# Paged gathers by one indirect transfer per request, and index scores on 128 contraction rows, in a hybrid decoder step

### What is the reference?

```python
def _index_topk(qi, wi, ki, q_pos, k_pos, n_top):
    r = jax.nn.relu(jnp.einsum('bthd,bld->bthl', qi, ki).astype(jnp.float32) * (D_I ** -0.5))
    sc = jnp.einsum('bthl,bth->btl', r, wi.astype(jnp.float32) * (H_I ** -0.5))
    sc = jnp.where(k_pos[None, None, :] <= q_pos[None, :, None], sc, -jnp.inf)
    _, idx = lax.top_k(sc, n_top)
...
# prompt, in blocks of 128 queries
        idx, valid = _index_topk(qi_blk, wi_blk, ki, p_blk, pos, n_top)
        return _sparse_attend(q_blk, _gather_rows(kv_b, idx), valid)
...
# decoding: 8 requests, 32 pages each, found through page_table
    ki_all = jnp.concatenate([c_dsa_ik[page_table].reshape(Bd, P, D_I), ki.astype(c_dsa_ik.dtype)], axis=1)
    idx, valid = _index_topk(qi, wi, ki_all, pos, kpos, n_top)
    ...
    yb = _sparse_attend(qb, kv_sel, valid)
```

### What was edited?

The page numbers are turned once, at the start, into a table `block_of` that holds for partition p and request b the quarter page that the partition takes (page p // 4, quarter p % 4, 32 positions). GpSimd then loads a request's index keys (1 MB) or its key and value rows (4 MB) by one indirect transfer each; the decoding index has two such buffers for a request instead of six for 8 pages. A turned pair of key columns is the stationary operand of one multiplication of 128 rows by 16 columns, whose 16 columns are the 8 heads' queries twice, once in the upper 64 rows and once in the lower, with zeros in the other rows. The prompt's index scores go head by head, the blocks inside; GpSimd copies a head's queries into one half of a 128-row tile whose other half is zero, and TensorE multiplies 128 rows by 128 rows. The layout of positions changes, so the order of ties in the decoding selection is counted in another way; the 26 halving steps stay.

```diff
+        landed = {name: ctx.enter_context(nc.semaphore(name)) for name in ("gathered0", "gathered1")}
...
+        def gather(eng, dst, cache, b):
+
+            n = cache.shape[0] * cache.shape[1] * 4
+            src = cache.rearrange("l n (a k) d -> (l n a) (k d)", a=4) if len(cache.shape) == 4 else \
+                cache.rearrange("l n (a k) c v d -> (l n a) (k c v d)", a=4)
+            return eng.indirect_dma_start(out=dst, out_offset=None, in_=src,
+                                          in_offset=bass.IndirectOffsetOnAxis(ap=block_of[:, b:b + 1], axis=0),
+                                          bounds_check=n - 1, oob_is_err=False)
+
+        def all_landed(eng, n):
+
+            nums = sorted(s.num for s in landed.values())
+            for q in range(2):
+                eng.wait_ge(S(f"gathered{q}"), 16 * ((n + 1 - q) // 2))
+            eng.dma_reset(range(nums[0], nums[-1] + 1))
...
         def index_prompt(qT, kiT, wi, pen, bg):
-            jobs = [(b, h) for b in range(2, NT) for h in range(H)]
+            jobs = [(b, h) for h in range(H) for b in range(2, NT)]
             NB = NT - 2
...
+                qz = [eq, junk]
+
                 @block.gpsimd
                 def _(pool):
+                    def query(h):
+                        if h >= 2:
+                            pool.wait_ge(S("ix_mm"), (h - 1) * NB)
+                        pool.tensor_copy(qz[h % 2][head_rows(h), :], qT[head_rows(h), h // 2, 0:SEQ]) \
+                            .then_inc(S("ix_qz"), 1)
+                        pool.wait_ge(S("ix_qz"), h + 3)
+
+                    for i in range(2):
+                        pool.memset(qz[i][head_rows(1 - i), :], 0.0).then_inc(S("ix_qz"), 1)
+                    query(0)
+                    query(1)
+                    for h in range(H):
+                        W_.upto("pool", pool, B0 * (h + 1) * NB // J)
+                        if h + 2 < H:
+                            query(h + 2)
                     W_.end("pool", pool)
 
                 def sc(j, w):
@@ -1011,11 +1089,12 @@
                         w = (b + 1) * P
                         if j >= 2:
                             pe.wait_ge(S("ix_relu"), j - 1)
-                        s = slice(64 * (h % 2), 64 * (h % 2) + 64)
+                        if b == 2:
+                            pe.wait_ge(S("ix_qz"), h + 3)
                         for i in range(0, w, 512):
                             n = min(512, w - i)
-                            ins = pe.matmul(sc(j, SEQ)[:, i:i + n], qT[s, h // 2, b * P:(b + 1) * P],
-                                            kiT[s, i:i + n], start=True, stop=True)
+                            ins = pe.matmul(sc(j, SEQ)[:, i:i + n], qz[h % 2][:, b * P:(b + 1) * P],
+                                            kiT[:, i:i + n], start=True, stop=True)
                         ins.then_inc(S("ix_mm"), 1)
...
-            R = 6
+            R = 2
...
-                kp = [sb(c, f"kp{i}", [P, IG, DH]) for i in range(R)]
+                kp = [sb(c, f"kp{i}", [P, NPG, DH]) for i in range(R)]
                 kpT = sb(c, "kpT", [P, 512])
                 kne = sb(c, "kne", [P, DB, DH])
-                qT = sb(c, "qiTd", [P, DB, H])
...
+                        eng.wait_ge(S("id_zero"), 2)
                         with nc.allow_non_contiguous_dma("the decoding queries, turned"):
                             for e in range(2):
                                 for b in range(DB):
-                                    eng.dma_start(qT[64 * e:64 * e + 64, b, :],
+                                    eng.dma_start(qT[64 * e:64 * e + 64, b, e * H:(e + 1) * H],
                                                   z[l, b, QI:QI + W].rearrange("(h d) -> d h", d=DH)) \
                                         .then_inc(S("id_c"), 16)
-                        eng.wait_ge(S("id_zero"), 1)
                         eng.dma_start(kne[0:1, :, :], z[l, :, KI:KI + DH].rearrange("(o b) d -> o b d", o=1)) \
                             .then_inc(S("id_kn"), 16)
-                    if k < len(groups) - 1:
-                        b, g = groups[k]
-                        if k >= R:
-                            eng.wait_ge(S("id_turn"), k - R + 1)
-                        if k % 2 == 0:
-                            numbers[:] = pages(eng, k * IG, 2 * IG)
-                        for i, v in enumerate(numbers[k % 2 * IG:k % 2 * IG + IG]):
-                            eng.dma_start(kp[k % R][:, i, :], io["cache_dsa_idx_k"][l, v]).then_inc(S(f"id_k{k % R}"), 16)
...
                     if 0 <= G < len(groups):
                         b, g = groups[G]
                         eng.wait_ge(S("id_tout"), G + 1)
-                        if b >= 1 and g == 0:
-                            eng.wait_ge(S("id_sc"), 2 * b)
+                        if b >= 2 and g == 0:
+                            eng.wait_ge(S("id_sc"), b - 1)
                         if b < 0:
-                            eng.wait_ge(S("id_sc"), 2 * DB)
-                        for i in range(IG):
-                            s_ = slice(64 * (i % 2), 64 * (i % 2) + 64)
-
-                            q = (g * IG + i) // 2 * H
-                            ins = eng.matmul(PS[:, 5 + i % 2, q:q + H], kpT[s_, (i // 2) * P:(i // 2 + 1) * P],
-                                             qT[s_, b if b >= 0 else i, :], start=True, stop=True)
+                            eng.wait_ge(S("id_sc"), DB - 1)
+                        flat = qT[:, :, :].rearrange("p b e -> p (b e)")
+                        for i in range(0, IG, 2):
+                            q = (g * IG + i) * H
+                            w = qT[:, b, :] if b >= 0 else \
+                                flat[:, 2 * H * i:2 * H * i + 6 * H].rearrange("p (a e) -> p a e", a=2)[:, :, 0:H]
+                            ins = eng.matmul(PS[:, 5 + b % 2 if b >= 0 else 5, q:q + 2 * H],
+                                             kpT[:, (i // 2) * P:(i // 2 + 1) * P], w, start=True, stop=True)
                         ins.then_inc(S("id_mm"), 1)
...
-                            eng.wait_ge(S(f"id_k{G % R}"), 16 * IG * (G // R + 1))
-                            src = kp[G % R]
+                            eng.wait_ge(S(f"gathered{b % R}"), 16 * (b // R + 1))
+                            src = kp[b % R][:, g * IG:(g + 1) * IG, :]
...
                 def pool(eng, k):
+                    for b in range(DB):
+                        if k != (0 if b < R else NIG * b - 1):
+                            continue
+                        if b >= R:
+                            eng.wait_ge(S("id_turn"), NIG * (b - R + 1))
+                        gather(eng, kp[b % R][:, :, :].rearrange("p k d -> p (k d)"), io["cache_dsa_idx_k"], b) \
+                            .then_inc(S(f"gathered{b % R}"), 16)
+                        eng.wait_ge(S(f"gathered{b % R}"), 16 * (b // R + 1))
                     if k == B0 - 1:
...
                         dv.wait_ge(S("id_mm"), (b + 1) * NIG)
-                        for e in range(2):
-                            src = PS[:, 5 + e, 0:NPG // 2 * H].rearrange("p (g h) -> p g h", h=H)
-                            d = tmp[:, :, :].rearrange("p (g e) h -> p e g h", e=2)[:, e]
-                            dv.scalar_tensor_tensor(out=d, in0=src, scalar=0.0,
-                                                    in1=wb[:, b, :].unsqueeze(1).to_broadcast([P, NPG // 2, H]),
-                                                    op0=ALU.max, op1=ALU.mult).then_inc(S("id_sc"), 1)
-                        dv.wait_ge(S("id_sc"), 2 * b + 2)
+                        dv.scalar_tensor_tensor(out=tmp[:, :, :],
+                                                in0=PS[:, 5 + b % 2, 0:NPG * H].rearrange("p (g h) -> p g h", h=H),
+                                                scalar=0.0, in1=wb[:, b, :].unsqueeze(1).to_broadcast([P, NPG, H]),
+                                                op0=ALU.max, op1=ALU.mult).then_inc(S("id_sc"), 1)
+                        dv.wait_ge(S("id_sc"), b + 1)
                         link(dv, dv.tensor_reduce(sc[:, b, 0:NPG], tmp[:, :, :], AX, ALU.add))
...
                 def load(eng, i):
                     if i >= 2:
                         eng.wait_ge(S("dd_av"), i - 1)
-                    for g in range(0, NPG, 16):
-                        for p, v in enumerate(pages(eng, bs[i] * NPG + g, 16)):
-                            eng.dma_start(kv[i % 2][:, g + p, :], io["cache_dsa_kv"][l, v].rearrange("p a n d -> p (a n d)")) \
-                                .then_inc(S(f"dd_kv{i % 2}"), 16)
+                    gather(eng, kv[i % 2][:, :, :].rearrange("p k e -> p (k e)"), io["cache_dsa_kv"], bs[i]) \
+                        .then_inc(S(f"gathered{i % 2}"), 16)
 
                 def load_new(eng, i):
-                    eng.dma_start(kvn[i % 2][0:1, :], z[l, bs[i]:bs[i] + 1, KB:KB + 256]).then_inc(S(f"dd_kv{i % 2}"), 16)
+                    if i >= 2:
```

(90 more changed lines are left out.)

1 line of the change is left out of this document (added).

### What did one profiled run look like?

The page is one execution under the profiler, slowest core; times in us unless marked ns, Lnnn a source line. Parts: engine busy times, 40 slices in busy tenths (PEclk is TensorE's granted clock), DMA queues, the critical chain, the costliest instruction groups (busy, mean ns, idle before and its releaser), DMA issues. The chain is left out here.

```text
span 6638.2 us, 61628 instructions
## 1 busy us (share of the span) xinstructions
PE 5244.2 (79%) x20264; PEld 3206.1 (48%) x20264; DVE 2472.6 (37%) x5049; ACT 1068.4 (16%) x2064; POOL 62.7 (1%) x80
## 2 busy tenths in 40 slices
PE   8766759882697689999987667598825977899989
PEld 3343414661365656664344434146613656566644
DVE  0287441728741111113112874417287411111131
ACT  0011200025132210000010112000251322100000
POOL 0000000000000000000000000000000000000000
PEclk9867779855797579999997677798557975799999
DMA  3167560120013122101121675511200131221010
GB/s 106 49 203 256 170 199 25 20 51 1 13 39 86 51 64 83 38 19 58 38 82 48 205 257 165 189 36 20 49 4 13 32 90 54 64 83 38 19 65 31
DMA packets 505100, 517.02 MB, mean 78 GB/s; under 512 B 232157, under 2 KB 318750, under 8 KB 504696
## 3 DMA queue, kind: packets, MB, share of 16 engines
q1 hardware_dynamic: 431048, 510.89, 24.3%
q10 hardware_dynamic: 73728, 2.13, 0.6%
HBM read 492.84 MB, written 25.17 MB: 78 GB/s over the span
## 5 line engine op out<-in xcount | busy, mean ns | idle before, releaser
L1727 PE MATMUL PS<-xT,wg 128*128 128x344 f32 x2304 | 695.0, 455 | 14.7 <-DMA Y<-in_w_a_dram 14.7
L1727 PEld LDWEIGHTS PS<-xT,wg 128*128 128x128 f32 x2304 | 440.3, 191 | 245.2 <-DMA Y<-in_w_a_dram 14.9
L317 PE MATMUL PS<-pf_w,xT 128*128 128x512 f32 (+3 forms) x1152 | 426.2, 522 | 9.8 <-DMA pf_w<-in_w_in_dram 9.8
L317 PE MATMUL PS<-pi_w,xT 128*128 128x128 f32 (+7 forms) x1440 | 311.4, 370 | 12.0 <-DMA pi_w<-in_w_in_dram 12.0
L1569 DVE SCALAR_TENSOR_TENSOR cv<-uT,cwT,cv 128x1024 f32<-128x1024 f32 x240 | 307.7, 1282 | 6.1
L317 PEld LDWEIGHTS PS<-pf_w,xT 128*128 128x128 f32 (+1 forms) x1152 | 198.4, 198 | 218.9 <-issue 208.8
L894 PE MATMUL PS<-vga,Pda 128*8 128x512 f32 x768 | 139.2, 812 | 161.4 <-DMA vga<-in_cache_fox_kv_dram 157.4
L317 PE MATMUL PS<-pu_w,xT 128*128 128x512 f32 (+1 forms) x576 | 256.5, 604 | 11.1 <-DMA pu_w<-in_w_in_dram 11.1
L317 PEld LDWEIGHTS PS<-pi_w,xT 128*128 128x128 f32 (+1 forms) x1440 | 214.0, 198 | 90.6 <-issue 67.4
L1825 PE MATMUL PS<-wo,mT 128*128 128x512 f32 (+1 forms) x576 | 247.9, 592 | 4.3 <-PEq L111 4.3
L493 PE MATMUL PS<-kT,fx_qz 128*128 128x512 f32 (+3 forms) x384 | 216.8, 687 | 42.0 <-DVE fx_nc L554 42.0
(11 more groups left out here) (428 smaller groups left out, 7769.9 us busy)
## 6 DMA issues: line engine op xcount, KB each, us to landing
kga<-in_cache_fox_kv_dram SPq DMA_DIRECT2D x384, 256.0 KB, 3.3
vga<-in_cache_fox_kv_dram SPq DMA_DIRECT2D x384, 256.0 KB, 4.3
kgb<-in_cache_fox_kv_dram SPq DMA_DIRECT2D x128, 256.0 KB, 3.2
vgb<-in_cache_fox_kv_dram SPq DMA_DIRECT2D x128, 256.0 KB, 4.3
kvb<-in_cache_dsa_kv_dram SPq DMA_DIRECT2D x256, 128.0 KB
wg<-in_w_in_dram SPq DMA_DIRECT2D x10, 2048.0 KB, 8.0
kp<-in_cache_dsa_idx_k_dram SPq DMA_DIRECT2D x512, 32.0 KB, 1.7
kva<-in_cache_dsa_kv_dram SPq DMA_DIRECT2D x128, 128.0 KB
```

The costliest lines, as they stand in the source:

```text
L317: ins = pe.matmul(PS[0:r, j % 4, 0:w], xT[:, k, cols(t)], wb[c % 2][:, k, 0:w], start=(k == 0), stop=(k == KT - 1))
L1727: ins = pe.matmul(PS[:, 2 * (j % 4), 0:TC], wg[q % 2][:, k, fs], xT[:, k, ts], start=(k == 0), stop=(k == KT - 1))
```

### How fast was the old version?

| | |
|---|---|
| median of 3 runs | 6617.61 us (6607.19 to 6625.59) |
| profiled execution, its own time | 6640.18 us |
| span of the profiled execution | 6638.2 us |
| TensorE busy, mean granted clock | 79% of the span, 0.808 |
| VectorE, ScalarE, GpSimd busy | 37%, 16%, 1% |
| DMA moved | 517.02 MB, mean 78 GB/s |

### What was expected?

The prediction took TensorE, at half clock, to bound the index stage. It summed 6618 - 140 (index stage) - 10 (convolution's stage) + 10 (table) = 6478 us, and predicted 6480 us, from 6380 to 6580.

### Faster or slower?

New time over old: 0.9832, so faster.

The changed kernel takes 6516.65 us (median of 3 runs, 6509.42 to 6516.73) against 6617.61 us: ratio 0.9832, with a 95% interval from 0.9808 to 0.9855, or 101 us less. The profiled execution took 6516.65 us, its span is 6515.0 us. The profiled execution before (6640.18 us) lay above its median, so the two traces differ by 123 us and not by 101.

What follows compares the result with a forecast made beforehand.

Steps and rivals of the forecast that it cites:

- TensorE is the bound of the index stage: Index stage: TensorE is the bound, busy all 40 us from 1460 to 1500 us, at half clock under 64-row work.
- 128 rows let the clock rise, seven chances in ten, 70 us a layer: Index stage: 128-row work lets TensorE's clock rise, though not all through; 70 us a layer, 140 in all; seven in ten.
- the forecast's own case of a clock that holds throughout: Index stage: 166 us of TensorE work takes 83 at full clock, the loop holds near 110; some 95 us a layer.
- the handshakes with ScalarE and VectorE as the limit near 110 us: Index stage at full clock: handshakes hold the loop near 110 us, though TensorE's work would take 83.
- Half the decoding multiplications, 38 us a layer at half clock: Index stage: halving the count of 8-column multiplications takes them from 75.5 to about 38 us, 38 us less a layer.
- those 45: Index stage at half clock: fewer multiplications and early gathers together save about 45 us a layer, 90 in all.
- Early gathers return 10 us at the start: Index stage, 1310 to 1340 us: early gathers may return 10 of 21 us waited; small loads of queries stay.
- 5 us a layer in the convolution's stage: Convolution's stage: one indirect transfer for the 4 MB shortens TensorE's two waits (38.5 us a layer); 5 us a layer, 10 in all.
- The feared slower gather: Convolution's stage: 4 MB gather takes twice the 32 transfers' time, 150 us lost; with half clock 6690 us; slower given 0.06.
- The table of page numbers costs 10 us once: At the start: building the new table costs about 10 us once.

### Why was the prediction right in sum and wrong in steps?

The main cause of the 101 us is that the index scoring, from the end of the projection ahead of it to the first count of the halving, became 91.5 us shorter in each layer (246.0 to 154.5 us), because two floors were lifted at once: TensorE at half clock, and the queue that issued 256 page loads. From this go 72 us that the faster transfers cost in two later projections. The forecast was 6480 us, and 6516.65 were measured.

**TensorE is the bound of the index stage: half of the truth, and the step that failed.** The forecast read a window in which TensorE was busy 40 of 40 us, and took the transfers only as a stall at the start. But from 1340 to 1380 us TensorE was busy 33.5 of 40 us, and it waited 13 times for pages, 32.8 us in all: the queue that issues the page loads needed 167.7 us of each layer for 256 of them. With the 128-row scores alone put into the kernel before, TensorE's clock rose to 0.74 and then 0.82, it was busy only 39 of 50 us, and the kernel gained 15 us (6609.9). With all of the change but the 128-row prompt scores, head order as before, the kernel took 6609.3. The whole change gave 6516.7. In the scoring stretch itself the two parts alone bring 15 and 38 us a layer, and together 91: a sum of the parts' gains would have missed it. (That second kernel's whole time holds the loss in the projections as well, so its 15 us are less than its stretch gains.)

**128 rows let the clock rise, seven chances in ten, 70 us a layer: right, size too small.** The clock was 0.50, the level of 1.2 GHz, and stood at 1.00, that of 2.4 GHz, from 1360 to 1440 us. A 512-column multiplication fell from 1108 to 595 ns. The stretch lost 91.5 us; the forecast's own case of a clock that holds throughout said 95. The Trainium skill says ("TensorE: Matmul & The Clock Gate", "What's actually happening") that the gate is set by how busy TensorE has been. The traces here do not bear that out for busy time alone: with the prompt scores on 64 rows, head by head, it was busy 50 of 50 us at 0.50, and with them on 128 rows 19.97 of 20 us at 1.00. Nor is it the rows alone: with the scores on 64 rows and the heads inside the blocks it ran at 0.79 for the last 40 us of the scores. The forecast also had the handshakes with ScalarE and VectorE as the limit near 110 us over 83 us of TensorE work. TensorE was busy 106 us of the changed stretch, and from 1360 to 1440 us without a gap (busy 19.94 to 19.97 of each 20 us), so it was the limit itself.

**Half the decoding multiplications, 38 us a layer at half clock: wrong.** The forecast took half the count for half the time. 528 multiplications of 64 rows filled 75.5 us, 0.14 us each; with the prompt scores on 64 rows head by head, which leaves the clock at 0.50, the 264 on 128 rows filled 62.3 us, 0.24 us each: 13 us less and not 38. Neighbours overlap in both (343 ns times 528 are 181 us, 376 ns times 264 are 99 us), those of 64 rows on alternate halves more. The Trainium skill tells of such concurrent row groups ("TensorE: Matmul & The Clock Gate", "Why this matters for your kernels"); the wide multiplications agree, as 96 of 1108 ns, 106 us in sum, filled 75.9 us on alternate halves. The dependence on order is shown as well: with the prompt scores on 64 rows and the rest of the change in place, the kernel took 6609.3 us with the heads inside the blocks, so that neighbours lie on alternate halves, and 6700.9 head by head. Part of that is the clock, which rose to 0.79 towards the end in the first and stayed at 0.50 in the second; at 0.50 in both orders, a wide multiplication filled 0.79 us in the kernel before (75.9 by 96) and 0.99 us head by head (83.1 by 84). Put back alone into the changed kernel, the 528 filled 37.1 us where the 264 fill 32.7, and each layer's stretch grew by 13 to 16 us. The step's sum has two slips besides: busy times of groups that overlap were added to 204 us, while TensorE as a whole was busy 181 us of the 246; and 38 and 10 us were carried on as 45. All of the change but the 128-row prompt scores brought 38 us a layer where those 45 were forecast, but in more ways than the forecast had: in the first layer TensorE was busy 157 us where it had been 181, idle 49 where it had been 65, and its clock rose to 0.79 at the end. How the 38 divide between fewer multiplications, the clock and earlier pages is not shown.

**Early gathers return 10 us at the start: not seen.** TensorE still waits 13.6 us there for small loads of queries, and 12.4 us for GpSimd's first zeros and copies; from the projection's end to the first turning of index keys it takes 34.5 us, before 34.8.

**5 us a layer in the convolution's stage: 14.7 and 12.3, right in kind and too small.** The queue needed 19 to 21 us to issue the 32 transfers of a request; one gather asks for the 4 MB at once, TensorE could use its rows 13.5 us later, and the two exposed waits fell from 19 to 11 us each. The feared slower gather, twice as long as the 32 transfers, did not come.

**The table of page numbers costs 10 us once: right.** TensorE's first work starts 9.7 us later.

**The term that was missing: 72 us given back in two projections.** The forecast had no term for the decoding loads that are woven into the projections `gb` and `gc`, so it put their price at nothing. In the kernel before, the queue issued the 64 transfers behind the weights and spread them over 45 us, and TensorE's longest wait there was 5.2 us; as two gathers of 4 MB at the stage's start they held the first weights back (landing after 12.1 us instead of 4.9) and each stage grew by 11 to 22 us. Moving the gathers behind the weights alone gained nothing that can be told (6504.7), since the small loads of queries then landed after 21 us. Holding the second gather back as well, until the first one's rows are in use, gave 6452.4 us: 48 of the 72 us came back in these stages, which shows the burst to be the cause of most of it. Some 6 us a stage remain against the kernel before (117.4 us in the mean against 111.3); that rest was not traced. The Trainium skill says ("DMA: Bandwidth & Descriptors", "Queues, rings and completion order") that the transfer engines take turns between queues by packets; that fits small loads that crawl beside a large one, but no run here shows the turns themselves.

So 21 us a layer of scoring and 8 us a layer in the convolution's stage that were gained beyond the forecast, and 36 us a layer lost in the projections, nearly cancelled, and that part of the hit is luck: the traces differ by 123 us where 138 were forecast. The medians differ by 101, since the trace of before was a slower execution than its median, and so the time landed 37 us from the 6480.

### What carries over to other kernels?

A window in which an engine is busy all the time does not make it the only floor: compare the whole stretch with what the issuing queue needs, first to last issue and the time ahead and behind, before pricing a faster engine. Busy times of groups that overlap do not add up: hold their sum against the engine's busy time in the same window. When a slow row of small transfers becomes one large one, ask what else wants to land in that moment: first weights, then the small loads, then the large one that is needed first, and the next only when the first is in use. Before padding 64-row multiplications, look at what one costs in busy time by count: two of them on alternate halves cost little more here than one of 128 rows (0.29 against 0.24 us at half clock), so most of the gain has to come from the clock.

### What did the runs show of the hardware that was not expected?

- Multiplications of 64 rows on alternate halves overlap more than on the same half: 96 of 1108 ns in 75.9 us, against 84 of 1111 ns in 83.1 us.
- TensorE fully busy, with the prompt scores on 64 rows head by head, stood at a granted clock of 0.50 for over 100 us, yet with the heads inside blocks of growing width it rose to 0.79 once the wide blocks came (busy 40 of 40 us at 0.50, then 40 of 40 at 0.79).
- One queue issued 256 loads of 32 KB in 167.7 us and 32 loads of 128 KB in 19 to 21 us, 0.65 and 0.6 us each.
- One indirect transfer of 4 MB in runs of 32 KB landed after 13.4 to 14.4 us when no other gather ran, and each of two in a burst after 20 us in the median, with stretches of 4 us at 390 to 475 GB/s; GpSimd was busy 1.0 to 1.5 us with each.
- Loads of 1 KB beside two such gathers landed after 21.1 us in the median, beside one after 11.2, and after 2.4 once both had landed.
